# First-branch value product with the values standing and the probabilities moving, the division ahead of the transpose

## The edit

In the first branch the value product has its operands exchanged: a 128x64 block of the values stands in the array and the transposed probabilities move, so that the output comes out as 64 rows of head dimension by 128 tokens. Two heads go to output rows 0 to 63 and 64 to 127 of one PSUM bank, with their products taking turns; so the product is done for every second unit of a prompt tile, for both heads at once. VectorE copies the bank straight to the transposed layout that the projection reads. The division by the sum is now done on the probabilities, on VectorE, in the step after their exponential and before their transpose. The six groups of transposes go; in their place the copy in SBUF is cut into high and low parts in four steps. The transposed probabilities get four buffers in place of two. The second branch keeps its products. Placements in SBUF move a little, and the scratch memory for DMA descriptors is given a size of 2048.

```diff
@@ -231,7 +231,7 @@
 
     while band:
         attend(1)
-    left = iter(range(TILES))
+    left = iter(range(4))
 
     def attend_or_turn():
 
@@ -240,9 +240,9 @@
             return
         if ("send_stats",) not in steps:
             steps.append(("send_stats",))
-        t = next(left, None)
-        if t is not None:
-            steps.append(("turn_a", t))
+        c = next(left, None)
+        if c is not None:
+            steps.append(("split_a", c))
 
     for i in range(8):
         if waiting:
@@ -303,7 +303,7 @@
         for s in self.steps:
             if s[0] == "unit":
                 self.unit_no[s] = len(self.unit_no)
-            elif s[0] in ("turn", "turn_qk", "turn_p", "turn_a", "turn_b", "turn2"):
+            elif s[0] in ("turn", "turn_qk", "turn_p", "turn_b", "turn2"):
                 self.turn_no[s] = len(self.turn_no)
                 if s[0] == "turn_qk":
                     self.qk_no[s] = len(self.qk_no)
@@ -314,6 +314,15 @@
         for n, c in enumerate(self.chunks):
             self.landed_total[n % RING] += 16 * len(c)
             self.landed.append(self.landed_total[n % RING])
+
+
+def out_groups(units):
+
+    group, n = [], -1
+    for u, (branch, t, segs) in enumerate(units):
+        n += not (branch == "A" and t < PROMPT_TILES and u % 2)
+        group.append(n)
+    return group
 
 
 def stat_col(branch, t, h):
@@ -383,9 +392,9 @@
         qT_a = sb(st, "qT_a", [P, 4, TOK])
         kT_a = sb(st, "kT_a", [P, A_KV, TOK], F32R)
         v_a = sb(st, "v_a", [P, TILES, A_KV * HD])
-        o_a = sb(st, "o_a", [P, TILES, A_HEADS * HD])
+        oT_a = sb(st, "oT_a", [P, 4, TOK])
         probs = sb(st, "probs", [P, 2, 512])
-        probsT = sb(st, "probsT", [P, 2, 512])
+        probsT = sb(st, "probsT", [P, 4, 512])
         tok = sb(st, "tok", [P, 2, 512])
         rot = sb(st, "rot", [P, 512])
         qkT_c = sb(st, "qkT_c", [P, 2, 512])
...
+        group = out_groups(units)
@@ -644,8 +659,7 @@
                     pe.wait_ge(*free_of(turn_free, plan.turn_no[("turn", i, 1)]))
                 if name == "ya0" and i == 0:
 
-                    for t in (TILES - 2, TILES - 1):
-                        pe.wait_ge(*free_of(turn_free, plan.turn_no[("turn_a", t)]))
+                    pe.wait_ge(oa_ready, 4)
                 if name == "yb0" and i == 0:
                     for c in range(2):
                         pe.wait_ge(*free_of(turn_free, plan.turn_no[("turn_b", 1, c)]))
@@ -726,7 +740,10 @@
             def turn_p(u):
                 n = plan.turn_no[("turn_p", u)]
                 width = sum(seg[2] for seg in units[u][2])
-                pe.wait_ge(expd, u + 1)
+                if units[u][0] == "A":
+                    pe.wait_ge(probs_scaled, u + 1)
+                else:
+                    pe.wait_ge(expd, u + 1)
                 wait_bank(pe, turn_free, n)
                 for b in range(width):
                     last = pe.transpose(turn_ps[n % 2][:, b * P:(b + 1) * P],
@@ -735,23 +752,38 @@
 
             def pv(u):
                 branch, t, segs = units[u]
+                if u + 1 < len(units) and group[u + 1] == group[u]:
+                    return
 
                 pe.wait_ge(*free_of(turn_free, plan.turn_no[("turn_p", u)]))
-                if u >= 2:
-                    pe.wait_ge(out_read, u - 1)
+                bank = out_ps[group[u] % 2]
+                if group[u] >= 2:
+                    pe.wait_ge(out_read, group[u] - 1)
+                if branch == "A":
+                    if group[u - 1] == group[u]:
+                        pe.wait_ge(*free_of(turn_free, plan.turn_no[("turn_p", u - 1)]))
+                        pair = [(u - 1, 0), (u, 0)]
+                    else:
+                        pair = [(u, 0), (u, segs[0][2])]
+                    h, k0, nk = segs[0]
+                    v_cols = slice(h // A_GROUP * HD, (h // A_GROUP + 1) * HD)
+                    for j in range(nk):
+                        for x, (owner, b) in enumerate(pair):
+                            last = pe.matmul(bank[x * HD:(x + 1) * HD, 0:P], v_a[:, k0 + j, v_cols],
+                                             probsT[:, owner % 4, (b + j) * P:(b + j + 1) * P],
+                                             start=(j == 0), stop=(j == nk - 1))
+                            if j == nk - 1:
+                                last.then_inc(out_done, 1)
+                    return
                 b = 0
                 for s, (h, k0, nk) in enumerate(segs):
                     for j in range(nk):
 
-                        if branch == "A":
-                            v = v_a[:, k0 + j, :]
-                        else:
-                            first = int(branch) * GW + h // 2 * P
-                            v = v_b[:, k0 + j, first:first + P]
-                        last = pe.matmul(out_ps[u % 2][:, s * P:(s + 1) * P], probsT[:, u % 2, b * P:(b + 1) * P],
-                                         v, start=(j == 0), stop=(j == nk - 1))
+                        first = int(branch) * GW + h // 2 * P
+                        last = pe.matmul(bank[:, s * P:(s + 1) * P], probsT[:, u % 4, b * P:(b + 1) * P],
+                                         v_b[:, k0 + j, first:first + P], start=(j == 0), stop=(j == nk - 1))
                         b += 1
-                last.then_inc(out_done, 1)
+                last.then_inc(out_done, 2)
 
             def up(i, v):
 
@@ -814,14 +846,6 @@
                     turn_p(s[1])
                 elif kind == "pv":
                     pv(s[1])
-                elif kind == "turn_a":
-                    n, t = plan.turn_no[s], s[1]
-                    pe.wait_ge(out_read, len(units))
-                    wait_bank(pe, turn_free, n)
-                    for c in range(4):
-                        last = pe.transpose(turn_ps[n % 2][:, c * P:(c + 1) * P],
-                                            o_a[:, t, c * P:(c + 1) * P], ident[:, :])
-                    last.then_inc(turned, 1)
                 elif kind == "turn_b":
                     n, seq, c = plan.turn_no[s], s[1], s[2]
                     pe.wait_ge(weighted, B_GROUPS)
@@ -1017,16 +1041,14 @@
                     u, n = s[1], plan.turn_no[s]
                     width = P * sum(seg[2] for seg in units[u][2])
                     act.wait_ge(turned, n + 1)
-                    if u >= 2:
-                        act.wait_ge(out_done, u - 1)
-                    act.activation(probsT[:, u % 2, 0:width], turn_ps[n % 2][:, 0:width],
+                    if u >= 4:
+                        act.wait_ge(out_done, 2 * group[u - 4] + 2)
+                    act.activation(probsT[:, u % 4, 0:width], turn_ps[n % 2][:, 0:width],
                                    ACT.Copy).then_inc(turn_free[n % 2], 1)
-                elif kind == "turn_a":
-                    n, t = plan.turn_no[s], s[1]
-                    act.wait_ge(turned, n + 1)
-                    act.activation(oTa_hi[:, :, t * P:(t + 1) * P],
-                                   turn_ps[n % 2][:, :].rearrange("p (c t) -> p c t", c=4),
-                                   ACT.Copy, scale=0.5).then_inc(turn_hi, 1)
+                elif kind == "split_a":
+                    c = s[1]
+                    act.wait_ge(out_read, group[-1] + 1)
+                    act.activation(oTa_hi[:, c, :], oT_a[:, c, :], ACT.Copy, scale=0.5).then_inc(oa_hi, 1)
                 elif kind == "turn_b":
                     n, seq, c = plan.turn_no[s], s[1], s[2]
                     first, width = (0, PROMPT) if seq == 0 else (PROMPT, SAMPLE)
@@ -1239,19 +1261,29 @@
                 link(dve.tensor_reduce(cols, dst.rearrange("p (s w) -> p s w", s=ns), AX_X, ALU.max))
                 dve.tensor_scalar(cols, cols, -1.0, None, ALU.mult).then_inc(maxed, 1)
 
+            def normalise(u):
+                branch, t, segs = units[u]
+                ns, width = len(segs), segs[0][2] * P
+                col = stat_col(branch, t, segs[0][0])
+                dve.wait_ge(expd, u + 1)
+                link(dve.reciprocal(den[:, col:col + ns], den[:, col:col + ns]))
+                for s in range(ns):
+                    part = probs[:, u % 2, s * width:(s + 1) * width]
+                    last = dve.tensor_scalar(part, part, den[:, col + s:col + s + 1], None, ALU.mult)
+                last.then_inc(probs_scaled, 1)
+
             def take_out(u):
                 branch, t, segs = units[u]
                 ns, h = len(segs), segs[0][0]
                 col = stat_col(branch, t, h)
-                src = out_ps[u % 2][:, 0:ns * P].rearrange("p (s w d) -> p s w d", w=2, d=HD)
-                dve.wait_ge(out_done, u + 1)
+                if u + 1 < len(units) and group[u + 1] == group[u]:
+                    return
+                bank = out_ps[group[u] % 2]
+                dve.wait_ge(out_done, 2 * group[u] + 2)
                 if branch == "A":
```

(25 more changed lines are left out.)

## What the kernel has to compute

```python
def axial_gqa(q, k, v, q_gain, k_gain):
    q = axial(rmsnorm(q, q_gain))
    k = axial(rmsnorm(k, k_gain))
    def block(qi):
        s = jnp.einsum("bqkgd,bskd->bkgqs", qi, k).astype(jnp.float32) * scale
        p = jax.nn.softmax(s, axis=-1)
        return jnp.einsum("bkgqs,bskd->bqkgd", p.astype(v.dtype), v)
    ...

def layer(x, ...):
    z = rmsnorm(x, g_mix) @ w_in
    qa, ka, va, qb, kb, vb, ga, gb = jnp.split(z, cuts, axis=-1)
    ya = axial_gqa(qa, ka, va, q_gain, k_gain) @ w_a_out
    yb = dilated_attention(qb, kb, vb) @ w_b_out
    x = x + (jax.nn.sigmoid(ga) * ya + jax.nn.sigmoid(gb) * yb) @ w_out
    h = rmsnorm(x, g_mlp)
    return x + jnp.square(jax.nn.relu(h @ w_up)) @ w_down
```

## Baseline

| what | before |
|---|---|
| time, median of 3 runs | 1217.58 us (1216.61 to 1217.84) |
| span of the profiled execution | 1214.0 us |
| TensorE busy, whole span | 1178.8 us (97%) |
| VectorE, ScalarE, GpSimd busy, whole span | 546.6, 410.1, 321.0 us |
| mean granted TensorE clock | 0.997 |
| 140 to 180 us: TensorE, VectorE, ScalarE busy | 39.15, 22.24, 25.82 of 40 us |
| 180 to 220 us: the same | 39.32, 20.68, 26.41 of 40 us |
| 220 to 270 us: the same | 47.87, 27.90, 31.37 of 50 us |

### Profiler output for the unedited kernel

One profiled execution on the slowest core, in us unless ns is written; L12 is line 12 of the kernel. 1 busy time (PEld: TensorE's weight loads), 2 busy tenths in 40 slices (PEclk: granted clock), 3 DMA queues, 4 the chain that ended last, 5 costly groups with the idle time before them and its releaser, 6 DMA issues.

```text
span 1214.0 us, 16581 instructions
## 1 busy us (share of the span) xinstructions
PE 1178.8 (97%) x6222; PEld 1053.4 (87%) x6222; DVE 546.6 (45%) x992; ACT 410.1 (34%) x928; POOL 321.0 (26%) x244
## 2 busy tenths in 40 slices
PE   6898999999999999999999999999999999999997
PEld 4786899887888999999888989889898989898896
DVE  5866645555443332400614644435262534444354
ACT  6445666654454421212315321213021211213022
POOL 4331101011020332403524151504133232415020
PEclk9999999999999999999999999999999999999999
DMA  8022020200201021211331222222111222222202
GB/s 284 2 70 70 1 71 1 63 8 1 70 1 64 9 72 37 87 49 39 127 134 51 71 70 70 70 69 69 64 38 38 68 69 69 69 69 69 69 0 104
DMA packets 44820, 74.51 MB, mean 61 GB/s; under 512 B 7264, under 2 KB 15840, under 8 KB 44768
## 3 DMA queue, kind: packets, MB, share of 16 engines
q1 hardware_dynamic: 41472, 69.47, 17.1%
q10 hardware_dynamic: 3296, 4.34, 1.0%
HBM read 70.57 MB, written 3.22 MB: 61 GB/s over the span
## 4 chain that ended last, share of the span: by engine, by line
PE 90%; DVE 6%; ACT 2%; issue 1%; DMA 0%; POOL 0%; SPq 0%; DVEq 0%; ACTq 0%
PE unit_ps L624 19%; PE unit_ps L626 18%; PE unit_ps L625 18%; PE score_ps L625 7%; PE score_ps L626 7%; PE score_ps L624 7%; PE out_ps L751 4%; PE score_ps L720 3%; PE turn_ps L732 2%; DVE q_lo L1337 1%; PE turn_ps L808 1%; PE score_ps L710 1%; PE turn_ps L799 1%; PE turn_ps L835 1%; DVE mix_part L1313 1%
## 5 line engine op out<-in xcount | busy, mean ns | idle before, releaser
L599 POOL TENSOR_TENSOR ring_lo<-ring_whole,ring_hi 128x512 fp32r<-128x512 f32 x236 | 312.4, 1346 | 854.7 <-ACT ring_hi L867 854.7
L624 PE MATMUL score_ps<-act_hi,ring_hi 128*128 128x384 f32 x512 | 171.4, 335 | 0.0
L625 PE MATMUL score_ps<-act_lo,ring_hi 128*128 128x384 f32 x512 | 171.1, 334 | 0.0
L626 PE MATMUL score_ps<-act_hi,ring_lo 128*128 128x384 f32 x512 | 171.1, 334 | 0.0
L624 PE MATMUL unit_ps<-ring_hi,act_hi 128*128 128x512 f32 x384 | 163.9, 427 | 4.4 <-DVE act_lo L1126 2.3
L877 ACT ACTIVATE relu<-score_ps 128x384 f32<-128x384 f32 x64 | 31.5, 492 | 379.6 <-PE score_ps L626 379.6
L867 ACT ACTIVATE ring_hi<-ring_whole 128x512 fp32r<-128x512 f32 x236 | 143.1, 626 | 43.1 <-DMA ring_whole<-in_w_up 23.3
L626 PE MATMUL unit_ps<-ring_hi,u_lo 128*128 128x512 f32 x384 | 153.2, 399 | 0.0
L625 PE MATMUL unit_ps<-ring_lo,act_hi 128*128 128x512 f32 x384 | 151.9, 396 | 0.0
L626 PE MATMUL unit_ps<-ring_hi,act_lo 128*128 128x512 f32 x384 | 151.8, 395 | 0.0
L625 PE MATMUL unit_ps<-ring_lo,u_hi 128*128 128x512 f32 x384 | 151.3, 394 | 0.0
(11 more groups left out here) (139 smaller groups left out, 1695.3 us busy)
## 6 DMA issues: line engine op xcount, KB each, us to landing
ring_whole<-in_w_up SPq DMA_DIRECT2D x64, 256.0 KB, 4.4
ring_whole<-in_w_down SPq DMA_DIRECT2D x64, 256.0 KB, 4.6
ring_whole<-in_w_in SPq DMA_DIRECT2D x48, 256.0 KB, 5.2
ring_whole<-in_w_in SPq DMA_DIRECT2D x64, 128.0 KB, 2.8
ring_whole<-in_w_out SPq DMA_DIRECT2D x16, 256.0 KB, 4.6
x_in<-in_x_prompt SPq DMA_DIRECT2D x4, 512.0 KB, 7.5
ring_whole<-in_w_a_out SPq DMA_DIRECT2D x8, 256.0 KB, 4.5
x<-in_x_prompt ACTq DMA_DIRECT2D x4, 512.0 KB, 5.2
```

Of the source, the lines that this page charges most:

```text
L599: pool.tensor_tensor(ring_lo[:, slot, :], ring_whole[:, slot, :], ring_hi[:, slot, :].bitcast(F32), ALU.subtract).then_inc(lo_cut, 1)
L624: pe.matmul(out, sta[0], mov[0], start=first, stop=False)
L625: pe.matmul(out, sta[0], mov[1], start=False, stop=False)
L626: return pe.matmul(out, sta[1], mov[0], start=False, stop=last)
```

## A guess before measuring

The prediction took the VectorE-ScalarE ring and TensorE to be at their limit together in the first branch's attention. Division 22 to 36 us, less 5, less 3.6, gave 13 to 27 us more; forecast 1232 us, range 1214 to 1243.

## On the chip

Slower: a run takes 1.7% more time than it did.

| what | before | after |
|---|---|---|
| time, median | 1217.09 us (4 runs, 1216.16 to 1217.84) | 1237.53 us (4 runs, 1235.62 to 1238.40) |
| ratio to before | 1 | 1.0166, 95% interval 1.0151 to 1.0180 |
| span of the profiled execution | 1214.0 us | 1235.0 us |
| TensorE busy, 100 to 300 us | 191.7 of 200 us | 166.7 of 200 us |
| mean granted TensorE clock, 100 to 300 us | 1.00 | 0.97 |

A forecast was written before the change was run, and what follows sets the result against it.

The forecast's parts named there:

- the ring: First branch's attention: query cuts, maximum, scaling and exponential on VectorE and ScalarE, about 4.0 us a unit, as long as TensorE's work.
- what stands behind the maximum: Old division and copy on VectorE, under the exponential; taking them away was to return nothing to the ring.
- The size of the division: New reciprocal and pass on VectorE, ahead of the maximum: 0.55 to 0.9 us a unit, 22 to 36 us for 40.
- the whole 0.69 us: Time of a 128x512 reduction on VectorE, halved to estimate the division's pass from SBUF at double rate.
- half of 42.3 us: TensorE's value product: 21 us saved if the two column halves run at once.
- waiting for the queries: On TensorE: what the 21 us saved turns into, with the ring slower than TensorE.
- the 5 us: What the ring waited for TensorE in the first branch's attention, some 5 us, was to be absorbed.
- The 24 transposes of the output: On TensorE: they vanish, which was to save 3.6 us.
- The sum: Whole kernel: 22 to 36, less 5, less 3.6, so 13 to 27 us more.

## Review

### Why the prediction was right, and which steps of it missed

The prediction forecast 1232 us (1214 to 1243) and slower at 0.77; measured were 1237.5 us.

- **The main cause.** The division of the probabilities on VectorE stands in the loops that set the pace of the first branch's attention. With it left out the changed kernel took 1211.9 us, 25.6 us less than its 1237.5; with it alone put into the kernel before, 1241.8 us, 24.5 us more than 1217.2.
- **Two loops, not one.** The prediction saw one, the ring: cut of the queries on VectorE, division, maximum, exponential on ScalarE, the next cut. It is there: one turn grew from 3.10 to 3.68 us, and ScalarE's wait for the maxima from 47.2 to 70.3 us. But a second loop goes through TensorE. Its transposes now wait for the division, the scores, the value product and the next parts of the projection stand behind the transposes in its order, and ScalarE and VectorE wait for what comes out of them. Each of the two alone holds the kernel back nearly as far as both:

| | transposes as changed | transposes one step later |
|---|---|---|
| division ahead of the maximum | 1237.5 us | 1233.8 us |
| division behind the maximum | 1236.8 us | 1213.7 us |

  Opening one loop alone brings 0.7 us (within the runs' spread) or 3.7 us, opening both 23.9 us. The step that missed: the prediction priced the division by its place inside the ring alone and took what stands behind the maximum, under the exponential, to cost nothing. That is so of the ring: with the division behind the maximum ScalarE's wait for the maxima went back to 47.7 us. But the kernel stayed at 1236.8 us, as TensorE then waited 30.7 us for the division. Part of that run's loss may be TensorE's clock, 0.95 against 0.97 in the changed kernel between 100 and 300 us.
- **The size of the division.** Forecast were 0.55 to 0.9 us a unit, 22 to 36 us. From the start of the reciprocal to that of the maximum pass 0.60 us, 24 us over 40 units, and ScalarE's wait for the maxima grew by 23.1 us. The multiplication over 128x512 took 0.49 us, where a maximum of the same size, read from PSUM, took 0.68, so the cost lies at the low end of the estimate. The Trainium skill says (VectorE: DVE Perf Modes, "What auto-detection actually checks") that an operation with a single source takes a mode through both ports if source and destination are in SBUF and their outermost dimensions are both even or equal. The trace agrees: in the run with the transposes one step later and the division behind the maximum, from 256 to 512 columns the multiplication grew by 0.14 us (0.35 to 0.49) and a maximum read from SBUF by 0.27 us (0.42 to 0.69). The forecast halved the whole 0.69 us; only the part that grows with the columns is halved.
- **Where TensorE's gain went.** Forecast was that half of 42.3 us would be saved and be lost in waiting for the queries. Saved were 16.6 us (25.7 left), and 19.5 us with the division left out, at a granted clock of 1.00; the forecast of 21 was nearly met, and the rest is clock. The waiting came at another place: 32.2 us ahead of the transposes for the division, and none for the queries. That the gain would not come through was right: with the two heads' products one after the other, 0.49 us more a full burst and 7.3 us in all, the kernel took 1238.4 us, 0.8 us more. Even without any division the new product and the vanished transposes, 23.1 us of TensorE's work, bring only 5.3 us; the ring between ScalarE and VectorE was close behind TensorE before (of the chain that ended last 90% lay on TensorE before, and 87% in this run).
- **The smaller terms.** ScalarE's waits for the transposes of the probabilities fell from 6.3 to 4.2 us and those before copying a unit from 4.0 to 3.0, so 3.1 of the 5 us were absorbed. The 24 transposes of the output were worth 3.6 us; the kernel regained 2.7 us behind the attention (23.7 to 21.0 us behind). Together the two terms were put at 8.6 us; without any division the kernel gained 5.3.
- **The sum and the number given.** The sum was 22 to 36, less 5, less 3.6, so 13 to 27 us; measured were 20.4, its middle. The 1232 us stands near the low end of this sum, 14.4 us above 1217.6, and the prediction gives no reason for that; it was 5.5 us too low. That the sum held with one of the two loops unseen is in part luck: the second adds little as long as the ring is long (3.7 us). The granted clock may have its part: it was 0.97 between 100 and 300 us after and 1.00 before, while TensorE waited more. How much of the time that is was not told apart.

### What to carry to other kernels

When a profile shows two engines waiting for each other in turn, and hardly for the third that looks full, anything put between their steps can cost its full duration (here 25.6 us for a division of 0.60 us in 40 units), and much of what is saved on the third turns into waiting (here all but 5.3 of 23.1 us). Before moving work along a pipeline, list every loop that it joins, also those that arise from an engine taking its instructions in order: here the transposes ahead of the scores and of the projection. If two loops are equally tight, an experiment that opens one shows little; open both (here 0.7 and 3.7 us apart, 23.9 us together) before a cause is struck off.

### What the runs showed of the hardware

- Products with 64 output rows on the two column halves took less time when they took turns between the halves. For two units of four key tiles in float32 the 16 records took 1.09 us with the heads taking turns and 1.58 us with the heads one after the other, as if the halves overlap; the old form, 128 rows for one head, took 1.05 us for 8. Part of the gain comes without the turns: 1.58 us against twice 1.05. There the standing block's load has a median of 137 ns in the new form against 192 in the old; that this is the reason is not shown.
- Most bursts of the half-width products have a gap ahead of the first load and one behind the burst, with no releaser named: 0.36 us at 157.48 us in the changed kernel and 0.17 us at 158.51. Between 105 and 300 us such gaps ahead of the loads sum to 6.8 us, against 0.7 before. The Trainium skill states (TensorEngine Tiling (Array Packing), "Key Properties") that a change of the tiling mode drains TensorE. The gaps agree with it; no run here took the change of mode away with all else equal.
- TensorE's granted clock fell behind waits. With the division moved behind the maximum, four transposes took 1.11 us right behind a wait of 2.39 us and 0.60 us later on; from 140 to 145 us of that run, behind a wait of 3.91 us, the granted clock was 0.50, the lower of its two levels (1.2 and 2.4 GHz).
- VectorE's passes over SBUF took far longer beside GpSimd. In the changed kernel the pair of cuts at 150.38 us took 1.58 us, while GpSimd ran from 148.91 to 151.52 us, and 0.59 us at 155.07 without it; a pair of half-width multiplications took 1.44 us at 285.21 us, while GpSimd ran from 283.63 to 286.24 us, and 0.62 us at 279.86 without it. From the timeline of the changed kernel:

```profile
148.91 2.61 POOL L614 TENSOR_TENSOR ring_lo<-ring_whole,ring_hi 128x512 fp32r<-128x512 f32 x2 [11.93 <-ACT ring_hi L891]
...
150.38 1.58 DVE L1369 TENSOR_TENSOR q_lo<-qT_a,q_hi 64x128 fp32r<-64x128 f32 x2
```
